# Hybrid decoder step: the first piece of the next sample's keys is turned ahead of `outputs`, and half of the last values is loaded one cycle sooner

**Profile.** The page is one execution under the profiler, slowest core; times in us unless marked ns, Lnnn a source line. Parts: engine busy times, 40 slices in busy tenths (PEclk is TensorE's granted clock), DMA queues, the critical chain, the costliest instruction groups (busy, mean ns, idle before and its releaser), DMA issues.

```text
span 3293.8 us, 63182 instructions
## 1 busy us (share of the span) xinstructions
PE 3175.5 (96%) x26559; PEld 3034.4 (92%) x26559; DVE 1756.1 (53%) x2112; ACT 1147.3 (35%) x1537; POOL 86.2 (3%) x173
## 2 busy tenths in 40 slices
PE   8999988999999999999999999789999999999998
PEld 7999755899999999999999987559999999999998
DVE  5455567455554454454545665665555544544544
ACT  3332255443322322322434313653333223223234
POOL 1000010000000000000000000200000000000000
PEclk9999989999999999999999999899999999999999
DMA  7553058765555555554565610886555545555454
GB/s 211 161 133 74 2 209 317 186 149 152 148 145 142 162 144 142 163 144 141 155 185 141 141 28 3 305 281 167 146 151 153 147 137 162 145 149 153 137 149 129
DMA packets 840103, 501.32 MB, mean 152 GB/s; under 512 B 87104, under 2 KB 813648, under 8 KB 839504
## 3 DMA queue, kind: packets, MB, share of 16 engines
q1 hardware_dynamic: 838700, 496.66, 53.3%
q0 software_dynamic: 832, 2.36, 0.2%
q10 hardware_dynamic: 420, 0.10, 0.0%
HBM read 485.71 MB, written 13.37 MB: 152 GB/s over the span
## 4 chain that ended last, share of the span: by engine, by line
PE 90%; DVE 4%; DMA 2%; ACT 2%; issue 1%; SPq 1%; ACTq 0%; DVEq 0%
PE PS L1518 89%; PE PS L1519 2%; DMA ckc<-in_cache_c_k 1%; DVE cK L1372 1%; DMA raw<-in_w_out 1%; SPq L478 0%; DVE wl L1008 0%; ACT Sout L847 0%; ACT wh L637 0%; SPq L480 0%; DVE S0T L1322 0%; ACT psm L874 0%; ACT tk L835 0%; DMA raw<-in_w_in 0%; DVE hl L1096 0%
## 5 line engine op out<-in xcount | busy, mean ns | idle before, releaser
L637 ACT ACTIVATE wh<-raw 128x2048 fp32r<-128x2048 f32 (+1 forms) x408 | 711.7, 1744 | 1240.9 <-PE PS L1518 1212.3
L1008 DVE TENSOR_TENSOR wl<-raw,wh 128x2048 fp32r<-128x2048 f32 (+1 forms) x408 | 848.8, 2080 | 409.2 <-ACT wh L637 408.5
L1518 PE MATMUL PS<-fh,wh 128*128 128x320 f32 x2816 | 870.6, 309 | 0.0
L1518 PE MATMUL PS<-fh,wl 128*128 128x320 f32 x2816 | 870.1, 309 | 0.0
L1518 PE MATMUL PS<-fl,wh 128*128 128x320 f32 x2816 | 870.1, 309 | 0.0
L1518 PEld LDWEIGHTS PS<-fl,wh 128*128 128x128 f32 x2816 | 528.5, 188 | 0.2
L1518 PEld LDWEIGHTS PS<-fh,wh 128*128 128x128 f32 x2816 | 528.5, 188 | 0.2
L1518 PEld LDWEIGHTS PS<-fh,wl 128*128 128x128 f32 x2816 | 528.5, 188 | 0.0
L1518 PE MATMUL PS<-hh,wh 128*128 128x320 f32 (+2 forms) x1696 | 521.6, 314 | 1.4 <-DVE wl L1008 1.4
L1518 PE MATMUL PS<-hh,wl 128*128 128x320 f32 (+2 forms) x1696 | 514.0, 309 | 0.0
L1518 PE MATMUL PS<-hl,wh 128*128 128x320 f32 x1664 | 510.3, 310 | 0.0
(11 more groups left out here) (333 smaller groups left out, 2553.4 us busy)
## 6 DMA issues: line engine op xcount, KB each, us to landing
raw<-in_w_gate SPq DMA_DIRECT2D x88, 1024.0 KB, 5.7
raw<-in_w_up SPq DMA_DIRECT2D x88, 1024.0 KB, 5.7
raw<-in_w_down SPq DMA_DIRECT2D x128, 704.0 KB, 4.7
raw<-in_w_in SPq DMA_DIRECT2D x56, 1024.0 KB, 5.6
cK<-in_cache_a_k SPq DMA_DIRECT2D x80, 512.0 KB, 7.7
cV<-in_cache_a_v SPq DMA_DIRECT2D x60, 512.0 KB, 13.0
raw<-in_w_in SPq DMA_DIRECT2D x32, 512.0 KB, 5.3
raw<-in_w_out SPq DMA_DIRECT2D x32, 512.0 KB, 4.5
```

Of the source, the lines that this page charges most:

```text
L637: act.activation(wh[j][:, 0:kts], raw[j][:, 0:kts], ACT.Copy).then_inc(sem["wh"], 1)
L1008: tt(wl[j][:, 0:kts], raw[j][:, 0:kts], wh[j][:, 0:kts].bitcast(F32), ALU.subtract).then_inc(sem["wl"], 1)
L1518: mm = lambda out, lhsT, rhs, start=True, stop=True: pe.matmul(out, lhsT, rhs, start=start, stop=stop, skip_group_check=True)
```

**Old kernel.**

| what | value |
|---|---|
| median of 3 runs | 3295.14 us (3292.21 to 3296.46) |
| profiled execution, its own time | 3295.76 us |
| its span in the profile | 3293.8 us |
| granted TensorE clock, mean | 0.984 |
| TensorE busy | 3175.5 us (96%) |
| VectorE busy | 1756.1 us (53%) |
| ScalarE busy | 1147.3 us (35%) |
| moved by DMA | 501.32 MB, mean 152 GB/s |

**Task.**

```
h = rms_norm(x); p = h @ w_in
A: dilated attention, 8 heads of 64; (window, dilation) = (128,1), (512,4), (2048,16), merged
B: RWKV-7 time mixing, 8 heads of 64
C: window attention (128 behind), 16 query heads, 2 kv heads, a sink per head
x = x + concat(A, B, C) @ w_out
x = x + SwiGLU(rms_norm(x))
```

**Change tried.** VectorE turns piece 0 of the next keys directly behind `scores(q)`, ahead of `outputs(q - 1)` and `front(b)`; the other five pieces stay where they were. SP issues the five `cX` loads in round q = 1 behind `next_values(1)` instead of in round q = 2 between `next_keys(2)` and `next_values(2)`; the wait for `souts` moves with them. The number of instructions and of loads stays.

```diff
                 for q in range(1, NB // 2):
                     next_keys(q)
-                    if q == 2:
+                    next_values(q)
+                    if q == 1:
                         sp.wait_ge(sem["souts"], 16 * 8 * (l + 1))
                         for quad in range(3):
                             cache(NB - 1, "V", quad)
-                    next_values(q)
...
                     scores(q)
+                    if q < LASTQ:
+                        turn(q + 1, 0, 1)
                     if q:
                         outputs(q - 1)
                     if q < LASTQ:
                         if b:
                             front(b)
-                            turn(q + 1, 0, 2)
+                            turn(q + 1, 1, 2)
                             back(b)
                             turn(q + 1, 2, 6)
                         else:
-                            turn(q + 1, 0, 6)
+                            turn(q + 1, 1, 6)
```

**Outcome.** Change in run time: +0.16%.

The changed kernel takes 3297.43 us in the median of 16 runs (3293.53 to 3304.18), the kernel before 3292.0 us in 16 runs of the same comparison; the ratio is 1.0016, with a 95% interval of 1.001 to 1.0023. It is slower by about 5 us, less than the 0.2% that was set as the bound of no change, but clear of zero. The profiled execution took 3301.99 us with a span of 3300.0 us, some 5 us above its own median, as the one of before lay 4 us above the 3292.0; the two spans differ by 6.2 us.

A forecast was written before the change was run, and what follows sets the result against it. A sample-attention cycle was taken as bound by the next keys' loads, TensorE ending at the second `ckc`, not by VectorE. Terms 4.1 - 2.5 + 0 - 3.1 + 1.0 = -0.5 us on 3295.76 gave 3295.3 us, range 3289.5 to 3303.

The forecast's parts named there:

- no change by more than 0.2%: Whole kernel: time stays within 6.6 us of before, chance 0.68, against 0.10 and 0.22 for faster and slower.
- the issue gap in the filled stretches: Stretches 512.5 to 515 and 2133 to 2138: each may get a TensorE gap, 0 to 1.6 us, taken 0.5 each, +1.0.
- The clock: Cycle 1, layer 0: TensorE's clock falls after idling 3.3 us; bounds 0 and 3.4 us, taken 1.5.
- The late piece ahead of `outputs` in layer 0: Cycle 1: piece lands at 522.3, 7.5 us after issue; VectorE waits 3.35 us, smC's transposes start 3.3 us late.
- the +4.1 us of cycle 1: Layer 0, cycle 1, both edits: net +2.6 us from the late piece plus 1.5 us of clock.
- where 0.65 us was forecast: Layer 1, cycle 1: smC's transposes 0.65 us late behind turn and `outputs`, against 0.7 us given back; net 0.
- Cycle 2 of layer 0: Earlier-drained queue: the gap in keys(2) may go, -1.5 us, and `ckc` comes sooner, -1.0; together -2.5 us.
- 545.6: Layer 0: time the queue drains, 519.0 plus 2 x 13.3 us, ahead of the keys(3) issue at 546.95.
- Layer 1: Cycle 1: 0; cycle 2: gap -0.8, `ckc` landing sooner -0.6, saved clock -1.7; together -3.1 us.
- Landing of keys(3): Cycle 2: with an empty queue the second `ckc` lands 17.8 us after the first issue; the trace should show 18.
- The waits for psm and om in cycle 1: Both layers: TensorE's waits of 0.41 and 0.30 us on VectorE's turns are given back, 0.7 us each layer.
- The queue: Layer 0: load queue full from 485 to about 545, then empty.

The follow-up runs named there:

- turn_only: Kernel before with only the first piece's turn moved ahead of `outputs`, cX loads at their old place: 3295.59 us against 3293.94, ratio 1.0009.
- cx_last: Kernel before with the cX loads issued one cycle later, behind the keys of cycle 3, turn as before: 3294.73 us against 3293.94, ratio 1.0002.
- turn_cx_last: Kernel before with the early turn and cX loads behind cycle 3's keys, timed twice: 3290.14 us against 3293.94 (0.9991), 3291.22 against 3294.02 (0.999).
- split_load: Kernel before with two of the five cX loads one cycle sooner, turn as before: 3296.45 us against 3294.02, ratio 1.0001.
- turn_behind_outputs: Kernel before with the first piece turned behind `outputs` and ahead of `front(b)`, loads as before: 3292.36 us against 3294.02, ratio 0.9995.
- behind_cx_last: Kernel before with the first piece turned behind `outputs` and cX loads behind the keys of cycle 3: 3293.71 us against 3295.74, ratio 0.9999.
- load_only: Kernel before with only the cX loads one cycle sooner, timed twice: 3299.32 us against 3293.94 (1.002), 3297.27 against 3295.74 (1.0006).
- after_again: The changed kernel, both edits, timed and traced once more against the kernel before: 3298.39 us against 3294.02, ratio 1.0013.

**Why the prediction was right and where it was not.**

The time and the range held, and no change by more than 0.2% was the likeliest case. That the time itself, 3295.3 us, lies only 2.1 us from the 3297.43 measured is luck: it was counted from one execution at 3295.76 us, 3.8 us above the median of before in the 16 runs. The change was forecast at -0.5 us and measured at +5, so terms of the sum were wrong.

*The term that was mis-sized* is the issue gap in the filled stretches, taken at 0.5 us each as an expected value. In layer 1 no trace shows one at that place. In layer 0 all four traces with the five loads moved show it, 1.53 to 1.81 us, with 408 to 416 GB/s on the queue in the 2 us ahead of it; the eight others (before, turn_only, cx_last, both of turn_cx_last, split_load, turn_behind_outputs, behind_cx_last) have none there, with 0 to 45 GB/s. That is shown. With the clock behind it, it is the 4.7 us of the table of all traces, against the 0.5 us of this term. It comes with the loads and not with the turn: load_only has it in both traces, turn_only does not. Over both timings the 21 runs of load_only average 3298.2 us and the 28 of the changed kernel 3298.7 us, against 3294.7 us before, though the single ratios of load_only, 1.002 and 1.0006, lie far apart. What the early turn adds to the loads is not clear of noise.

What the gap is, the traces tell. Between the end of the first gap of keys(1) and the second, 86 + 6 + 32 + 2 + 2 = 128 products stand in the changed kernel. With their weight loads, of which the first ran ahead of the first gap, and one semaphore instruction these are 256 instructions. Counted so through TensorE's whole program, the first gap ends at instruction 9887 and the second at 10143. All 90 gaps that the profile puts down to "issue" in the sample cycles of the twelve traces stand a multiple of 256 instructions apart, within each layer. The Trainium skill, "Runtime: NRT & Kernel Launch", section "Instruction fetch mechanics", says that an engine's instructions are refilled in blocks of 256 by a DMA queue of its own, and that crossing a block is mostly hidden. The distance agrees with the trace, and so does the line of the changed kernel's page on the queue that carries instructions (packets, MB, share): 16.4 KB a packet. The cost, 1.5 to 1.8 us beside a full load queue, does not agree.

```profile
q8 instruction: 117, 1.92, 0.2%
```

The packets of that queue show the wait. The same line for two windows of the trace, before from 510 to 513 us, and changed from 513 to 516.5 us:

```profile
q8 instruction: 1, 0.02, 2.2%
```

```profile
q8 instruction: 1, 0.02, 1.9%
```

Before, this packet ends at 512.68, and TensorE comes to instruction 10143 at 514.4: nothing is to be waited for. In the changed kernel it ends at 516.84, and TensorE, which has done the last instruction of its block at 516.6, goes on at 518.37. In all twelve traces TensorE takes 4.2 us from instruction 9887 to the end of the block. The packet that ends ahead of 10143 starts 3.7 to 3.8 us after 9887 in the four traces with the gap and 1.1 to 1.8 us after it in the eight without, and takes 1.0 to 1.3 us in all of them. Each of the 90 gaps ends 1.2 to 1.6 us after such a packet has ended. So TensorE waits in these gaps for its next instructions, and they come late while the load queue is full. What holds the packet up, no trace shows.

In layer 1 the queue is as full when the window-key products run (410 GB/s from 2144 to 2146 in the changed kernel) and there is no gap: its gap in keys(1) lies 59 products further on (27 key products follow it, not 86), so that the next block ends among the transposes of smC, which TensorE reaches 13.6 us after the gap. The packet has that time to come.

*The clock* was priced at 1.5 us in cycle 1, behind the wait for `outputs`. It falls behind the gap instead, and the price has no one value: none in the first trace of load_only, and half speed from 518.4 to 531 in the first of the changed kernel, where keys(1) to keys(2) took 41.74 us against 36.45 us in after_again, and 34.42 and 39.28 us in the two traces of load_only. Over many runs the clock's share of the whole change is about the 1.7 us worked out above.

*The late piece ahead of `outputs` in layer 0*, +3.3 us, did not cost that: TensorE's gap comes first and hides it, and the second load landed 5.2 us after its issue, not 7.5. That the +4.1 us of cycle 1 are near the 4.7 us of the traces is therefore luck. In layer 1, where 0.65 us was forecast, the late piece costs 1.38 us (after_again 1.62), because the piece was waited for 1.82 us and not under 1. Without the moved loads it is real too (turn_only), and it goes when the turn stands behind `outputs`.

*Cycle 2 of layer 0*: the gap in keys(2) was to vanish, -1.5 us. It did not: 1.71 us, 1.86 in after_again. The step that failed is the time at which the queue drains: 545.6 has values(2) directly behind keys(2). But they are issued as TensorE frees `cV`, which was from 534.41 on; the queue had run empty (16 GB/s from 533 to 535), and then was full again up to 550 (391 GB/s from 546), and the gap ends at 551.5. Emptying the queue further ahead (cx_last) left it as well. Another gap of before went in its place: the 1.40 us ahead of 549.20, behind keys(2), which no trace with the five loads moved shows.

*Layer 1*, -3.1 us forecast: 101.08 to 98.88, -2.2 us, and 98.98 in after_again. It is the sum of two parts. Up to the end of keys(2) it is 2.6 us slower, where nothing was forecast, and from there to the end of keys(3) 4.8 us faster (33.98 to 29.14 us). A part of the 2.2 us is chance: with the loads at their old place turn_only and turn_behind_outputs have 98.91 and 99.26 us, and the four traces with the loads moved 97.25 to 98.98. The mechanism is as forecast as far as TensorE idles less and the clock holds in front of keys(3). That the clock holds because of the shorter wait is not shown: in load_only TensorE waits 2.71 us for `ckc` there, and the twelve dummy products behind it still take 2.12 us, not 4.05. *Landing of keys(3)*: the second `ckc` is used 18.1 us after the first issue in layer 0 (557.89 to 575.97), as the 17.8 us said. *The waits for psm and om in cycle 1* (0.7 us) went. *The queue* ran full from 484 to 531, but for a dip at 517 (254 GB/s), then empty until values(2), and was empty again before the next keys, as forecast, though at 551 and not at 545.

Why the early turn with late loads seems to gain and each of the two alone does not is not settled: the first piece then finds an empty queue in every cycle, but no run took this apart from the waits that it causes and removes.

**What to carry to other kernels.**

A stretch in which a load queue stands empty is not free to be filled. Before it is filled, see which engine runs through its instructions fastest there and whether it shows unexplained gaps wherever the queue is full: here TensorE's next 256 instructions came late then. Counting the instructions from gap to gap told what the gaps were. A turn of work moved ahead of a copy that another engine waits for pays only if its data are there by then, so see what stands ahead of those data in the queue, or put the turn behind the copy. Effects of a few microseconds in three milliseconds need many runs, sorted by the granted clock, and more than one trace of the same kernel: in layer 0 the first trace of load_only shows hardly any loss, the first of the changed kernel more than twice the mean of the four.

**What the runs showed of the hardware.**

TensorE, with nothing to wait for that the profile puts a name to, stood still for 1.5 to 1.8 us at the same instruction, 10143, in four traces while some 400 GB/s of other loads were moving, and ran through it in the eight others, with 45 GB/s or less. The 90 gaps of this kind stand a multiple of 256 instructions apart within a layer, and each ends 1.2 to 1.6 us after a packet of 16,384 bytes on the queue that carries instructions. The packet ahead of instruction 10143 started 3.7 to 3.8 us after TensorE had begun the block before it where the load queue was full, and 1.1 to 1.8 us after where it ran empty.

The gap at instruction 10143 was followed by full clock in one run, by two stretches of together 8.6 us at 0.62 and 0.59 in another, and by at least 11 and 12.6 us at half clock in two more.
